# Experts' output products of pairs two to four in five passes a round instead of six

### Which function is being tuned?

```python
def swiglu(x, w1, w3, w2):
    return (jax.nn.silu(x @ w1) * (x @ w3)) @ w2

def moe_swiglu(x, w_router, w1, w3, w2):
    bn, s, d = x.shape
    t = x.reshape(bn * s, d)
    logits = (t @ w_router).astype(jnp.float32)
    top_val, top_idx = lax.top_k(logits, TOP_K)
    top_w = jax.nn.softmax(top_val, axis=-1)
    combine = jnp.sum(jax.nn.one_hot(top_idx, N_EXPERTS, dtype=jnp.float32) * top_w[..., None], axis=1)
    out = jnp.zeros_like(t)
    for e in range(N_EXPERTS):
        out = out + combine[:, e:e + 1].astype(t.dtype) * swiglu(t, w1[e], w3[e], w2[e])
    return out.reshape(bn, s, d)
```

### Which lines change?

The outputs of the heavy sets (96 columns of the array) take 32 of the light expert's 64 slots along (`output_rows`, tiles of 64, 32 and 32 columns, banks 4 and 5). The other 32 slots of all four light sets are made at once, in four tiles of 32 columns (`output_rest`, banks 6 and 7). So a round has four passes of the first kind and one of the second, in place of four and two. Their places in the order of the round change, and with them where sets are released: `output_rows` releases its heavy set, `output_rest` the four light ones. The routing weights are laid out to match, and `scatter` takes 128 rows of both sums.

```diff
--- before.py
+++ after.py
@@ -108,6 +108,7 @@
 FIRST_USE = [(0, 1), (2,), (3, 4), (5,), (6, 7)]
 COL_OF = [0, 96, 192, 256, 320, 416, 512, 576]
 LAST_PART = [0, 1, 1, 2, 3, 3, 4, 4]
+LIGHT = (2, 3, 6, 7)
 
 
 def parts_before(p, r=0):
@@ -116,6 +117,10 @@
 
 def turns_before(p, r=0):
     return QUADS * N_FULL + 5 * (ROUNDS * (p - N_FULL) + r)
+
+
+def weights_picked(p):
+    return 4 * N_FULL + 6 * (p + 1 - N_FULL) if p >= N_FULL else 4 * (p + 1)
 
 
 def cap_of(p):
@@ -1143,34 +1148,42 @@
                         pe.wait_ge(sems("gathered_act"), 4 * (p + 1) + 2)
                     nc.tensor.transpose(bank[3][:, 0:P], act_u[i % 3], ident[:, :]).then_inc(sems("turn_full"), 1)
 
-                def output_packed(p, r, s_):
-
-                    n = set_at(p, 2 * r, s_)
-                    pe.wait_ge(sems("turn_out"), turns_before(p, r) + LAST_PART[s_] + 1)
-                    if r == 0 and s_ == 0:
+                def output_rows(p, r, h, l):
+
+                    n = set_at(p, 2 * r, h)
+                    pe.wait_ge(sems("turn_out"), turns_before(p, r) + max(LAST_PART[h], LAST_PART[l]) + 1)
+                    if r == 0 and h == 0:
                         pe.wait_ge(sems("scatter_out"), 4 * p)
                     for hh in range(2):
-                        last = mm(bank[4 + hh][0:CAP_M, :], act_cols[:, COL_OF[s_]:COL_OF[s_] + CAP_M],
-                                  slot(n)[:, 2 * KD * P + hh * 512:2 * KD * P + (hh + 1) * 512],
-                                  start=(r == 0 and s_ == 0), stop=(r == ROUNDS - 1 and s_ == 5))
+                        for s_, off, width, row_ in ((h, 0, 64, 0), (h, 64, 32, 64), (l, 32, 32, 96)):
+                            last = mm(bank[4 + hh][row_:row_ + width, :],
+                                      act_cols[:, COL_OF[s_] + off:COL_OF[s_] + off + width],
+                                      slot(set_at(p, 2 * r, s_))[:, 2 * KD * P + hh * 512:2 * KD * P + (hh + 1) * 512],
+                                      start=(r == 0 and h == 0), stop=(r == ROUNDS - 1 and h == 5))
                     release(last, n)
 
-                def output_pair(p, r, s0):
-
-                    pe.wait_ge(sems("turn_out"), turns_before(p, r) + LAST_PART[s0 + 1] + 1)
+                def output_rest(p, r):
+
+                    pe.wait_ge(sems("turn_out"), turns_before(p, r) + 5)
                     for hh in range(2):
-                        for i in range(2):
-                            n = set_at(p, 2 * r, s0 + i)
-                            last = mm(bank[6 + hh][i * CAP_L:(i + 1) * CAP_L, :],
-                                      act_cols[:, COL_OF[s0 + i]:COL_OF[s0 + i] + CAP_L],
+                        for i, s_ in enumerate(LIGHT):
+                            n = set_at(p, 2 * r, s_)
+                            last = mm(bank[6 + hh][32 * i:32 * (i + 1), :],
+                                      act_cols[:, COL_OF[s_]:COL_OF[s_] + 32],
                                       slot(n)[:, 2 * KD * P + hh * 512:2 * KD * P + (hh + 1) * 512],
-                                      start=(r == 0 and s0 == 2), stop=(r == ROUNDS - 1 and s0 == 6))
+                                      start=(r == 0), stop=(r == ROUNDS - 1))
                             if hh:
                                 release(last, n)
 
+                def output_end(p, r):
+
+                    output_rows(p, r, 4, 6)
+                    output_rows(p, r, 5, 7)
+                    output_rest(p, r)
+
                 def spread_turns(p):
 
-                    pe.wait_ge(sems("wpick_ready"), 4 * (p + 1))
+                    pe.wait_ge(sems("wpick_ready"), weights_picked(p))
                     for u in range(2):
                         for t in range(NT):
                             last = nc.tensor.transpose(bank[2][:, (2 * u + t) * P:(2 * u + t + 1) * P],
@@ -1184,9 +1197,8 @@
                     for t in range(NT):
                         for hh in range(2):
                             for u, yg in ((0, yg_h), (1, yg_l)):
-                                rows_ = slice(0, P if u else cap_of(p))
-                                last = mm(bank[4 + 2 * t + hh][:, :], spread[rows_, u, t * P:(t + 1) * P],
-                                          yg[rows_, hh * 512:(hh + 1) * 512], start=(u == 0), stop=(u == 1))
+                                last = mm(bank[4 + 2 * t + hh][:, :], spread[:, u, t * P:(t + 1) * P],
+                                          yg[:, hh * 512:(hh + 1) * 512], start=(u == 0), stop=(u == 1))
                             last.then_inc(sems("scatter_full"), 1)
 
                 all_out()
@@ -1219,24 +1231,21 @@
                     for r in range(ROUNDS if p >= N_FULL else 0):
                         hidden_packed(p, r, 0)
                         if r:
-                            output_pair(p, r - 1, 6)
+                            output_end(p, r - 1)
                         else:
                             scatter(p - 1)
                         hidden_packed(p, r, 1)
                         turn_packed(p, r, 0)
                         hidden_packed(p, r, 2)
-                        output_packed(p, r, 0)
                         turn_packed(p, r, 1)
                         hidden_packed(p, r, 3)
                         turn_packed(p, r, 2)
-                        output_packed(p, r, 1)
+                        output_rows(p, r, 0, 2)
                         turn_packed(p, r, 3)
-                        output_pair(p, r, 2)
                         hidden_packed(p, r, 4)
                         if r == ROUNDS - 1 and p < N_HEAVY - 1:
                             gather(p + 1)
-                        output_packed(p, r, 4)
-                        output_packed(p, r, 5)
+                        output_rows(p, r, 1, 3)
                         turn_packed(p, r, 4)
                     for q in range(QUADS if p < N_FULL else 0):
                         hidden_heavy(p, q, 0)
@@ -1255,7 +1264,7 @@
                     if p < N_FULL:
                         output_light(p, QUADS - 1)
                     else:
-                        output_pair(p, ROUNDS - 1, 6)
+                        output_end(p, ROUNDS - 1)
                 scatter(N_HEAVY - 1)
 
             def forgetting():
@@ -2025,11 +2034,17 @@
                 def wpicks(p):
 
                     for t in range(NT):
-                        v.tensor_scalar(wpick[:, t, 0:CAP], iota_s, rplace[:, t, p:p + 1], rcomb[:, t, p:p + 1],
-                                        ALU.is_equal, ALU.mult).then_inc(sems("wpick_ready"), 1)
-                        c = slice(N_HEAVY + p, N_HEAVY + p + 1)
-                        v.tensor_scalar(wpick[:, t, CAP:2 * CAP].rearrange("p (i s) -> p i s", i=2),
-                                        iota_s[:, 0:CAP_L].unsqueeze(1).to_broadcast([P, 2, CAP_L]),
+                        c, w_ = slice(N_HEAVY + p, N_HEAVY + p + 1), cap_of(p)
+                        v.tensor_scalar(wpick[:, t, 0:w_], iota_s[:, 0:w_], rplace[:, t, p:p + 1],
+                                        rcomb[:, t, p:p + 1], ALU.is_equal, ALU.mult
+                                        ).then_inc(sems("wpick_ready"), 1)
+                        if p >= N_FULL:
+                            v.tensor_scalar(wpick[:, t, w_:CAP], iota_s[:, 32:CAP_L],
+                                            rplace[:, t, c], rcomb[:, t, c], ALU.is_equal, ALU.mult
+                                            ).then_inc(sems("wpick_ready"), 1)
+                        copies, each = (4, 32) if p >= N_FULL else (2, CAP_L)
+                        v.tensor_scalar(wpick[:, t, CAP:2 * CAP].rearrange("p (i s) -> p i s", i=copies),
+                                        iota_s[:, 0:each].unsqueeze(1).to_broadcast([P, copies, each]),
                                         rplace[:, t, c], rcomb[:, t, c], ALU.is_equal, ALU.mult
                                         ).then_inc(sems("wpick_ready"), 1)
 
@@ -2154,8 +2169,7 @@
                     dve.wait_ge(sems(f"free{slot_of[n]}"), use_of[n] + 1)
                     for hh in range(2):
                         hs = slice(hh * 512, (hh + 1) * 512)
-                        c = cap_of(p)
-                        v.tensor_copy(yg_h[0:c, hs], bank[4 + hh][0:c, :]).then_inc(sems("yg_out"), 1)
+                        v.tensor_copy(yg_h[:, hs], bank[4 + hh][:, :]).then_inc(sems("yg_out"), 1)
                         if hh == 0:
                             dve.wait_ge(sems("spread_full"), p + 1)
                             v.tensor_copy(spread, bank[2][:, :].rearrange("p (u t) -> p u t", u=2)
```

### What did one profiled run look like?

One profiled execution on the slowest core, in us unless ns is written; L12 is line 12 of the kernel. 1 busy time (PEld: TensorE's weight loads), 2 busy tenths in 40 slices (PEclk: granted clock), 3 DMA queues, 4 the chain that ended last, 5 costly groups with the idle time before them and its releaser, 6 DMA issues.

```text
span 2329.9 us, 32180 instructions
## 1 busy us (share of the span) xinstructions
PE 2238.2 (96%) x13651; PEld 1462.5 (63%) x13651; DVE 670.9 (29%) x1414; ACT 333.9 (14%) x863; POOL 10.9 (0%) x36
## 2 busy tenths in 40 slices
PE   6999999999899999999999999999999999789999
PEld 6676777776666664545555454456577766547776
DVE  5762133352300011001101111235421225842222
ACT  3211000411100000000000000111311121431111
POOL 1000000000000000000000000000000000000000
PEclk8989999998899999999999999999999999799999
DMA  9744577510799979998999899923134444013430
GB/s 404 312 190 160 188 317 299 224 55 1 296 425 393 384 291 410 422 425 352 422 424 424 353 422 424 399 103 114 73 122 158 157 167 190 28 41 149 153 144 18
DMA packets 55698, 584.44 MB, mean 251 GB/s; under 512 B 6288, under 2 KB 6800, under 8 KB 8720
## 3 DMA queue, kind: packets, MB, share of 16 engines
q1 hardware_dynamic: 54576, 579.53, 61.5%
q10 hardware_dynamic: 992, 3.02, 0.4%
HBM read 581.47 MB, written 1.05 MB: 250 GB/s over the span
## 4 chain that ended last, share of the span: by engine, by line
PE 91%; DVE 6%; ACT 1%; issue 1%; DMA 0%; DVEq 0%; SPq 0%; ACTq 0%
PE bank L944 20%; PE bank L1134 16%; PE bank L958 9%; PE bank L1153 6%; PE bank L741 6%; PE bank L767 5%; PE bank L909 5%; PE bank L1070 4%; PE bank L1164 3%; PE bank L1081 2%; PE bank L1097 2%; PE bank L1114 1%; PE bank L677 1%; PE bank L1188 1%; PE bank L1059 1%
## 5 line engine op out<-in xcount | busy, mean ns | idle before, releaser
L944 PE MATMUL bank<-h_t,ring 128*128 128x256 f32 x2112 | 466.1, 379 | 0.0
L944 PEld LDWEIGHTS bank<-h_t,ring 128*128 128x128 f32 x2112 | 401.1, 190 | 80.0 <-issue 28.7
L1134 PE MATMUL bank<-ring,scr 128*32 128x256 f32 (+1 forms) x3696 | 342.8, 380 | 0.0
L1134 PEld LDWEIGHTS bank<-ring,scr 128*32 128x32 f32 (+1 forms) x3696 | 198.6, 121 | 128.7 <-issue 36.2
L958 PE MATMUL bank<-ring,proj 128*128 128x512 f32 x528 | 237.5, 593 | 0.2
L1914 DVE SCALAR_TENSOR_TENSOR proj<-bank,cols,proj 128x254 f32<-128x254 f32 (+1 forms) x176 | 76.8, 478 | 344.6 <-ACT proj L2788 339.5
L958 PEld LDWEIGHTS bank<-ring,proj 128*128 128x128 f32 x528 | 100.1, 190 | 100.2 <-issue 95.2
L2054 DVE TENSOR_TENSOR scr<-scr,bank 128x128 f32<-128x128 f32 x105 | 30.2, 288 | 427.8 <-ACT scr L2823 427.8
L741 PE MATMUL bank<-ring,h_t 128*128 128x384 f32 (+1 forms) x448 | 139.3, 472 | 0.2 <-DVE scr L2215 0.2
L767 PE MATMUL bank<-h_t,ring 128*128 128x256 f32 x576 | 128.5, 383 | 3.0 <-DVE proj L1753 3.0
L1153 PE MATMUL bank<-ring,proj 128*96 128x512 f32 x268 | 126.1, 601 | 0.0
(11 more groups left out here) (478 smaller groups left out, 2045.4 us busy)
## 6 DMA issues: line engine op xcount, KB each, us to landing
ring<-in_stream SPq DMA_DIRECT2D x316, 1536.0 KB, 9.8
scr<-in_stream SPq DMA_DIRECT2D x25, 1536.0 KB, 11.7
proj<-in_stream SPq DMA_DIRECT2D x24, 1536.0 KB, 11.6
x<-in_x ACTq DMA_DIRECT2D x1, 1024.0 KB, 5.4
ring<-in_stream SPq DMA_DIRECT2D x1, 1024.0 KB, 30.0
gate<-in_b_ada SPq DMA_DIRECT2D x2, 512.0 KB, 20.2
out<-x SPq DMA_DIRECT2D x4, 256.0 KB, 2.1
cols<-in_cols SPq DMA_DIRECT2D x1, 1014.5 KB, 23.7
```

The lines of the kernel that those rows point to most:

```text
L944: last = mm(b[:, u * T:(u + 1) * T], w[:, u, k, :], h_t[:, k, :], start=(k == 0), stop=(k == KD - 1))
L1134: last = mm(bank[i % 3][row_:row_ + width, 0:2 * P].rearrange("p (u f) -> p u f", u=2), hg[:, k, lo:lo + width], w[s_][:, :, k, :], start= ...
```

### How fast was the old version?

| what | value |
|---|---|
| time, median of 3 runs | 2319.07 us (2317.31 to 2333.43) |
| profiled execution, own time | 2331.65 us |
| its span | 2329.9 us |
| mean granted TensorE clock | 0.973 |
| TensorE busy (PE) | 2238.2 us, 96% |
| VectorE (DVE), ScalarE (ACT) busy | 29%, 14% |
| DMA over the span | 584.44 MB, 251 GB/s in the mean |

### Faster or slower?

Change in run time: +12.9%.

The changed kernel takes 2620.53 us (median of 4 runs, 2619.46 to 2624.13) against 2319.27 us: the ratio is 1.1287, 95% interval 1.1259 to 1.1314. That is 301 us more, or 14.3 us for each of the 21 packed rounds. Its profiled execution has a span of 2617.8 us.

The account below looks back on a forecast made before the run. With TensorE gapless and the weight stream as busy, the late release was to bind: 26.0 + 1.6 + 3.6 + 5.3 = 36.5 us a round against 29.5, about 133 us more, giving 2455 us, range 2425 to 2530.

Parts of the forecast that it names:

- The path that binds: Packed rounds: TensorE works without a gap, weight stream as busy; a round takes 29.48 us, eight sets need 29.7 us.
- The late release: Light sets released after the next round's first hidden product and two more passes; period 36.5 us against 29.5, about 133 us.
- the 1.6 us for start and landing: Added to the 26.0 us of streaming seven sets after the release; a 256 KB store takes 2.1 us, 0.6 of it transfer.
- The first hidden product: After the seven sets are streamed, the following round's first hidden product takes 3.6 us, before three output passes of 5.3.
- the fall of the clock: TensorE's granted clock was 0.53 in a sparse stretch; such a fall would mostly hide behind the stream.
- twenty periods: Packed rounds: twenty such periods and a shorter first one starting with full slots add 7.0 x 19, about 133 us.
- The mixed tiles: If 64-wide and 32-wide tiles do not run together, each mixed pass doubles; two stand ahead of the release, 3.5 us a round.
- a risk of 70 us: Doubled mixed passes ahead of the release, 3.5 us a round, would add some 70 us more.
- the 37 us of TensorE's work: One of six output passes a round removed, 1.77 us, 37 us over 21 rounds; little of it could show.

### Why the direction was right and the time was too low

**The main cause.** The change costs 301 us by two mechanisms, each of which was measured by itself. Tiles of 64 and 32 columns do not run at once: a pass of 64 + 32 + 32 takes 3.98 us where the old pass of 96 takes 1.8. The kernel before, with its 96-column products only split in 64 + 32, takes 2509 us (+190) without a single wait for the stream in the packed rounds. And the light expert's sets are released last: the kernel before with only its output passes moved to the change's places takes 2499 us (+180), with TensorE waiting for DMA. With the changed kernel's tiles made four of 32 columns and the light sets' rest made in two passes, so that two of the four (sets 2 and 3 of the round) come free in mid-round, the time is 2347 us: both costs go together when both causes are taken away.

**The path that binds (right).** The prediction said that TensorE has no gap and the stream is as busy as it, so that the pass saved in each round could show little. TensorE is at 100% and the stream at 407 to 424 GB/s in the packed rounds of before; nothing of the saving is seen in any run with the late release.

**The late release (right mechanism, size too small).** The prediction saw that slots are filled in order, that the fourth set of a round waits for the release of the third one of the round before, and that seven sets must then be streamed ahead of the next first hidden product. It put the round at 26.0 + 1.6 + 3.6 + 5.3 = 36.5 us (seven sets, their start and landing, that product, three output passes), and 7.0 us times 19 rounds at 133 us. With this mechanism alone in the changed kernel (its tiles of 64, 32 and 32 columns made four of 32) the kernel took 2506 us, so the cost is 187 us. The fifteen rounds that have a full round of the same pair ahead of them took 39.6 us in the mean: 30.4 + 3.9 + 5.3.

The mis-sized term is the 1.6 us for start and landing, taken from a 256 KB store (whose 2.1 us less 0.6 are 1.5): it was 4.4 (30.4 - 26.0). In the round that was looked at, where it was 4.7, the first set landed 6.3 us after its issue, 2.6 more than the 3.71 us a set takes in a stream that never stops, and the six behind it took 24.1 us instead of 22.3. The Trainium skill, page "DMA: Bandwidth & Descriptors", section "Anatomy of one DMA", has a fixed cost of about 2.0 us, beside the time of its bytes, for a transfer of the GpSimd path. Here, on SyncE's queue, the 2.6 us measured decide.

The first hidden product was a smaller error. The prediction had set the fall of the clock down as mostly hidden behind the stream. That holds for the third hidden product, which ran slow in every round (5.0 to 6.6 us behind waits of 6 to 7 us) but has another wait behind it. The first one has only passes and the release behind it; it ran slow in 5 of 18 rounds, 5.1 us instead of 3.5, which makes 3.9 us in the mean of the fifteen, 0.3 more than predicted.

The number of rounds was wrong too. The prediction spoke of twenty periods, multiplied by 19, and only fifteen are of this kind: at 10.1 us they make 152 us. The first packed round of all starts with full slots and is as short as before (28.8 us), and the two rounds around each change of pair add about 10 us together. That gives 171 of the 187 us; the other 16 are no more than the spread between runs of the kernel before. So a count that was too high hid a part of the error in the size.

**The mixed tiles (the step that failed).** The prediction priced the passes of the change at the old 1.77 us each, named the other case only as a risk of 70 us, and did not put it in the sum. The changed kernel against the same with four tiles of 32 columns is 2620.5 against 2505.8: 115 us. Per pass the loss is 2.2 us, not 1.8. Two of the four passes of a round lie between the first hidden product and the release, and there they count in full: 9.65 us with the third pass (1245.26 to 1254.91) instead of 5.29 (1244.24 to 1249.53), 4.4 us a round. The other two lie where TensorE would have waited for the stream, but one of them holds the stream up: the slot of the seventh set is free only after the pass of the round's first heavy set. In the changed kernel this set is asked for 23.4 us after the release, not 22.3, and lands 6.5 us after the sixth, not 4.4. SyncE's issues of the seventh and the eighth set, the first of them 0.3 us after that pass has ended (1232.62):

```profile
1232.91 8.00 SPq L496 DMA_DIRECT2D ring<-in_stream  x2
```

From the release to the first hidden product there are 31.5 us in the mean instead of 30.4, while that product always runs at the full clock. That makes 5.1 us in each of fifteen rounds, 77 us. The rest of the 115 lies in the first rounds of the pairs and around the changes of pair, where the kernel with equal tiles waits little and the slow passes all count: in the first pair, from the first transpose to that of the second round there are 43.9 us instead of 28.8.

Of the 166 us by which the forecast was too low, the late release has 51 and the mixed tiles 115. With its own 70 us for the tiles the sum would have been 2525, still too low.

**Why the rows did not warn of it.** The trace of before has 32-column tiles side by side, and 64-column tiles side by side, in hidden products and output pairs, never a 64 next to a 32 in one pass. The split of the 96 slots into three pieces of 32 in the first hidden product (`PIECES[0]`) is of this kind too. That the tiles run together was measured for equal widths and carried over to unequal ones. The Trainium skill, page "TensorE: Matmul & The Clock Gate", Part 3, "The mechanism", says that tiles at different places of the array overlap. The runs here agree for equal widths: a pass of four 32-column tiles takes 1.86 us. They part from it for unequal ones, where half a pass takes 1.98 us.

**How the two add up.** Alone, the mixed tiles cost 190 us (2509 us) and the late release 187 (2506 us, with the change's five passes; 180 with the old six), 377 together; the change cost 301. They overlap, since part of the slower passes is done while the stream would have been waited for.

**What stays open.** With four tiles of 32 columns and the early release, 28 us were left, and 25.5 of them lie in the packed rounds. In the round that was looked at, 0.93 of 1.44 us are waits that the order of that kernel makes; 0.5 us of busy time has no cause shown. Five passes of equal tiles with slots that come free in time were not tried, so it is not shown whether the 37 us of TensorE's work could be had: the stream, which is busy all through the 29.5 us of a round in the kernel before, would leave little of it. Why the clock fell at 5 of 18 first hidden products, behind waits of 1.8 to 3.1 us, and not at others behind 2.0 to 2.9, is open too.

### What carries over to other kernels?

When slots are filled in a fixed order, an operation that gathers the last use of several buffers in one place moves every refill behind it: count how many transfers must follow that release before the next work can begin, and add what lies from there to the release again. Make small tiles that should run together of one width (four of 32 instead of 64 + 32 + 32), and take the price of a tile shape only from a row that has this shape. A stall in each round can cost a second time at the lower clock: here one of 5 to 7 us did so each time, one of 0.5 to 3 us in 5 of 18 rounds, and it counts where the slowed work is on the path.

### What did the runs show of the hardware?

- Matmuls of 64 and 32 columns beside each other in the array take 3.96 us for a pass of two 512-column halves, those of 64 + 64 take 1.77, four of 32 take 1.86: unequal widths take turns. Half a pass takes 1.98 us, 0.2 more than 2 x 0.88, so by this estimate about 0.1 us is lost at each change of width.
- After a wait of 5.6 us for the stream the granted clock was 0.50, and a hidden product took 5.5 us instead of 3.6. Behind waits of 0.5 to 3.1 us another one took 5.1 us in 5 of 18 rounds (the shortest of these waits was 1.8) and 3.5 in the other 13 (the longest 2.9).
- The first 1.5 MB set of a stream that is started anew landed 6.3 us after its issue, where one takes 3.71 when the stream never stops. The seventh was in 30.7 us after the release, 4.7 more than at the 424 GB/s of the stream that never stops.
